# Half-row weight units of 512 columns, all queries of the first tile ahead of its experts, and a gather released by one head

**Trace summary.** How to read it: one execution, slowest core, us unless ns; L and a number is a source line. 1 busy time by engine, 2 the same in 40 slices (tenths; PEclk the granted TensorE clock), 3 DMA queues, 4 the chain that set the end, 5 groups by cost and what they waited for, 6 DMA issues and landing times.

```text
span 3101.9 us, 39016 instructions
## 1 busy us (share of the span) xinstructions
PE 2396.6 (77%) x13088; PEld 1040.4 (34%) x13088; DVE 1977.8 (64%) x4707; ACT 1271.3 (41%) x3741; POOL 1250.8 (40%) x1064
## 2 busy tenths in 40 slices
PE   6667857899887688778698588887888566667775
PEld 6534425554453244223253144332344111111110
DVE  1455654657736776778646776787744877777644
ACT  1133633349333433663333343584333433333333
POOL 0132333233424343444334443444433455446563
PEclk9788878998998899778698699897889666665666
DMA  7499999998999999999999999999999999999997
GB/s 231 162 381 371 404 386 347 360 393 347 407 366 400 398 408 408 417 390 418 413 397 409 401 406 409 413 421 380 411 400 412 410 422 421 421 393 422 421 421 330
DMA packets 277809, 1203.90 MB, mean 388 GB/s; under 512 B 26600, under 2 KB 144872, under 8 KB 146536
## 3 DMA queue, kind: packets, MB, share of 16 engines
q0 software_dynamic: 147456, 1073.81, 84.6%
q1 hardware_dynamic: 130152, 127.60, 12.5%
HBM read 1199.24 MB, written 2.10 MB: 387 GB/s over the span
## 4 chain that ended last, share of the span: by engine, by line
DMA 44%; PE 36%; DVE 7%; issue 5%; ACT 4%; POOL 3%; SPq 0%; POOLq 0%; DVEq 0%; ACTq 0%
DMA arena<-in_uv,eidx 33%; PE bank L1029 21%; PE acc L1217 14%; DMA unit<-in_w_in 6%; DMA unit<-in_w_query 4%; DVE arena L1015 3%; POOL arena L534 3%; ACT L701 1%; DMA unit<-in_w_out 1%; ACT diag L710 1%; PE heads L1029 1%; ACT L626 1%; ACT wts L704 1%; ACT gelu L701 1%; PE bank L1121 0%
## 5 line engine op out<-in xcount | busy, mean ns | idle before, releaser
L534 POOL DMA_INDIRECT arena<-in_uv,eidx x1024 | 1220.5, 1192 | 1674.8 <-PE acc L1217 1432.5
L1015 DVE CUSTOM_DVE_ANT_0 arena<-arena,h_nat 128x1024 f32<-128x1024 f32 x1024 | 1254.1, 1225 | 870.5 <-DMA arena<-in_uv,eidx 860.3
L1217 PE MATMUL acc<-arena,diag 64*64 64x512 f32 x8192 | 1372.8, 759 | 448.4 <-ACT diag L710 362.3
L701 ACT ACTIVATE gelu<-dots 128x1 f32<-128x1 f32 x1024 | 207.9, 203 | 1408.3 <-DVE dots L1015 1385.3
L1217 PEld LDWEIGHTS acc<-arena,diag 64*64 64x64 f32 x8192 | 257.2, 154 | 1171.5 <-ACT diag L710 883.7
L1029 PE MATMUL bank<-hT,unit 128*128 128x256 f32 (+1 forms) x2400 | 512.6, 363 | 126.9 <-DMA unit<-in_w_in 49.1
L1029 PEld LDWEIGHTS bank<-hT,unit 128*128 128x128 f32 x2400 | 390.4, 201 | 355.4 <-issue 225.2
L710 ACT ACTIVATE diag<-identc,wts 128x64 f32<-128x64 f32 x1024 | 358.8, 350 | 33.3
L704 ACT ACTIVATE wts<-gelu,gate 128x1 f32<-128x1 f32 x1024 | 304.4, 297 | 33.4
L1029 PE MATMUL bank<-unit,hT 128*128 128x256 f32 x896 | 226.9, 396 | 5.5 <-issue 5.3
L1029 PEld LDWEIGHTS bank<-unit,hT 128*128 128x128 f32 x896 | 164.2, 193 | 110.9 <-issue 91.0
(11 more groups left out here) (127 smaller groups left out, 1331.9 us busy)
## 6 DMA issues: line engine op xcount, KB each, us to landing
unit<-in_w_in SPq DMA_DIRECT2D x55, 1024.0 KB
unit<-in_w_query SPq DMA_DIRECT2D x40, 1024.0 KB
unit<-in_w_out SPq DMA_DIRECT2D x20, 1024.0 KB
arena<-in_uv,eidx POOLq DMA_INDIRECT x1024
x<-in_x SPq DMA_DIRECT2D x4, 512.0 KB, 9.6
out<-hT SPq DMA_DIRECT2D x4, 512.0 KB, 5.4
gain<-in_norm_g SPq DMA_DIRECT2D x2, 512.0 KB
wsp<-in_w_spatial SPq DMA_DIRECT2D x2, 256.0 KB
```

The costliest lines, as they stand in the source:

```text
L534: nc.gpsimd.indirect_dma_start(arena[:, n % NBUF, :], None, uv, bass.IndirectOffsetOnAxis(ap=eidx[:, seq % 2, j:j + 1], axis=0)).then_inc( ...
L701: nc.scalar.activation(gelu[:, group], dots[:, group], ACT.Gelu_apprx_tanh).then_inc(s_ge, GROUP)
L1015: V.tensor_tensor_reduce(out=uu, in0=uu, in1=h_nat[:, seq % 3, :], scale=1.0, scalar=0.0, op0=ALU.mult, op1=ALU.add, accum_out=dots[:, n % ...
L1217: ins = nc.tensor.matmul(acc[rows][cols * HALF:(cols + 1) * HALF, :], diag[own, n % NBUF, :], arena[own, n % NBUF, D + f * 512:D + (f + 1) ...
```

**Old kernel.**

- median of 3 runs: 3100.65 us (3096.69 to 3102.29)
- profiled execution: 3103.59 us, span 3101.9 us
- TensorE busy / VectorE / ScalarE / GpSimd: 77% / 64% / 41% / 40%
- mean granted TensorE clock: 0.809
- expert rows: 1024 gathers: 1073.81 MB, packets 84.6% of the 16 DMA engines' span
- weights and the rest: 127.60 MB, packets 12.5%
- weight units of 1 MB: 55 input, 40 query, 20 output projection
- all DMA: 1203.90 MB, mean 388 GB/s

**Reference program.**

```python
def peer_ffn(h, w_query, sub_keys, expert_u, expert_v):
    q = (ht @ w_query).reshape(T, PEER_HEADS, D_KEY)          # 8 heads, 256 wide
    s1 = einsum('thd,kd->thk', q[..., :D_HALF], sub_keys[0])  # 128 keys a half
    s2 = einsum('thd,kd->thk', q[..., D_HALF:], sub_keys[1])
    v1, i1 = top_k(s1, 16); v2, i2 = top_k(s2, 16)
    sc, ci = top_k(v1[..., :, None] + v2[..., None, :], 16)   # of 256 pairs
    e_idx = i1[ci // 16] * N_KEYS + i2[ci % 16]
    gate = softmax(sc)
    # for every token, its 8 * 16 experts:
    a = einsum('chkd,cd->chk', expert_u[e_idx], x)
    out = einsum('chk,chkd->cd', gelu(a) * gate, expert_v[e_idx])
```

**Modification.** Most weight units become 512 columns by half of the rows (512), still 1 MB, in pieces of 2 KB; only the three convolution inputs keep 256 columns by all rows. A product of 512 columns therefore takes two units and fills two banks: first the upper half of the rows into both, then the lower half. The scores leave the ring of four banks and go to the two banks of the attention heads, with semaphores of their own. All steps of the first pass, its eight query products among them, now stand ahead of the first slot, and the next pass spreads over slots 0 to 84. The first chunk's routing numbers the experts of its first head before the second head's top-k begins, and GpSimd gathers the first 16 slots after that. The masking of the spatial weights on GpSimd, which waits for the layer's constants, moves from before the first norm's root to behind the gating root; some loads of constants and of `x` move behind the first weight units. The experts' sums are added to `x` after the second slot of the next tile in place of the fifth.

```diff
 COLS = 256
+PAIR = 512
...
 ACT_LAG, DVE_LAG, POOL_LAG = 5, 5, 10
-ADD_AT = 4
+ADD_AT = 1
 NORM_STEPS = 12
+FIRST_WINDOW = 84
 P_STEP, PV_STEP, OUT_STEP, AT_STEP, ATT_TAIL = 2, 4, 5, 6, 7
 
...
-    units = list(IN) + [("O", f) for f in range(N_OUT)] + [("QY", c) for c in range(NQ)]
+
+    units = [("G", 0, 0), ("G", 0, 1), ("CC", 0, None), ("CI", 0, None), ("CB", 0, None)]
+    units += [(name, 0, half) for name in "VQK" for half in range(2)]
+    units += [("O", f, half) for f in range(0, N_OUT, 2) for half in (1, 0)]
+    units += [("QY", c, half) for c in range(0, NQ, 2) for half in range(2)]
     NU = len(units)
+    HALVES = len([u for u in units if u[0] != "O" and u[2] == 0])
+
...
         order += [("T2", i, f) for i in range(nt) for f in range(2)]
-        order += [("QY", 0)]
-        for c in range(1, NQ):
-            order += [("QY", c), ("SC", c - 1)]
-        return order + [("SC", NQ - 1)]
+        return order + [("QY", c) for c in range(NQ)]
 
     place, at = {}, 0
     for p in range(NP):
...
     def tail_steps(nt):
-        return 3
+        return 2 * unit_steps(nt) + 2
+
+
+    def scores_at(p):
+        return 2 * unit_steps(len(passes[p][1])) - 2 if p else 1
+
+    def take_at(p):
+        return 2 * unit_steps(len(passes[p][1])) - 2 if p else 2
...
-            return 0, 20
         if p == 1:
-            return 20, first_slot(1) - 23
+            return 0, FIRST_WINDOW
         if p == 2 and len(passes[1][1]) == 1:
-            return pace(1)[1], first_slot(2) - 20
+            return FIRST_WINDOW, first_slot(2) - 20
         return first_slot(p - 1), first_slot(p) - 20
 
-    step_table = []
-
     def steps_done(n):
 
-        total = 0
-        for p in range(NP):
+        total = pass_steps(0)
+        for p in range(1, NP):
             a, b = pace(p)
-            lo = OPEN if p == 0 else 0
-            total += lo + (pass_steps(p) - lo) * min(max(n + 1 - a, 0), b - a) // (b - a)
+            total += pass_steps(p) * min(max(n + 1 - a, 0), b - a) // (b - a)
         return total + max(n + 1 - first_slot(NP - 1), 0)
 
     def due(n):
-        return steps_done(n) if n >= 0 else OPEN
+        return steps_done(n) if n >= 0 else pass_steps(0)
 
 
     def route_at(r):
...
-        return (12, 2) if r == 1 else (first_slot(p) + 27 * (c - 1) + (5 if p == 0 else 0), 1)
+        return (3, 2) if r == 1 else (first_slot(p) + 27 * (c - 1) + (5 if p == 0 else 0), 1)
...
-                sp.dma_start(wring[n % UNITBUF][:], src).then_inc(s_unit[n % UNITBUF], 16)
+                    w, o = w_in, {"G": O_G, "CC": O_C + 2 * CW, "CI": O_C, "CB": O_C + CW, "V": O_V, "Q": O_Q, "K": O_K}[name]
+                width = COLS if half is None else PAIR
+                rows = slice(0, DC) if half is None else slice(half * DC // 2, (half + 1) * DC // 2)
+                sp.dma_start(wring[n % UNITBUF][:].rearrange("p (c n) -> p c n", n=width),
+                             w[l, :, rows, o + f * COLS:o + f * COLS + width]).then_inc(s_unit[n % UNITBUF], 16)
 
             def load_forget(p):
...
-                            for t in range(TILES):
-                                if t not in passes[0][1]:
-                                    load_x(t)
+                for k, key in enumerate(units):
+                    load_unit(p, *key)
+                    if p == 0 and k == 0:
+                        sp.dma_start(bf[:], b_forget.rearrange("l h -> h l"), allow_slow_non_contiguous=True).then_inc(s_const, 16)
+                        sp.dma_start(mixg[:], mix_g.rearrange("l p c -> p l c")).then_inc(s_const, 16)
+                        sp.dma_start(bsp[:], b_spatial.rearrange("l p g -> p l g")).then_inc(s_const, 16)
...
+                            if t not in passes[0][1]:
+                                load_x(t)
 
             sp.wait_ge(s_h, first_seq[NP])
...
@@ -499,6 +529,10 @@
                     for e in range(unit_steps(nt)):
                         if (name, e) == ("CC", 1):
                             inverse_roots(gr[:, 0:nt * GG])
+                            if opens_layer(p):
+                                pool.wait_ge(s_layer, 16 * 3 * (l + 1))
+                                nc.gpsimd.affine_select(out=wsp[:], in_=wsp[:], compare_op=ALU.is_ge, fill=0.0, base=0,
+                                                        pattern=[[0, GG], [1, P]], channel_multiplier=-1).then_inc(s_mask, 1)
                         yield 1
                 yield from idle(4 + 3 * (nt * H + ATT_TAIL - 1))
                 inverse_roots(rm)
...
-            advance(work, OPEN, count)
+            advance(work, pass_steps(0), count)
             for n in range(NSLOTS):
                 advance(work, due(n - POOL_LAG) - count[0], count)
                 seq, j = n // SLOTS, n % SLOTS
-                if j % CS == 0:
-                    pool.wait_ge(s_idx, chunk_no(seq, j // CS) + 1)
+                if j % CS == 0 and n:
+                    pool.wait_ge(s_idx, HC * (chunk_no(seq, j // CS) + 1))
+                elif n in (0, K):
+
+                    pool.wait_ge(s_idx, n // K + 1)
...
-                            copy_out(qy[:, c % 2, 0:2 * N], p, "QY", c)
-                        if p == 0 and (c, e) == (QUERY_AT, 2):
-                            gate_exp(0, 0)
+                    ins.then_inc(s_taken, 1)
+
+                last = 2 * unit_steps(nt) - 1
+                for c in range(0, NQ, 2):
+                    for e in range(last + 1):
+                        if c and e - take_at(p) in (0, 1):
+                            take_scores(c - 2 + e - take_at(p))
+                        if e >= last - 1:
+                            k = c + e - last + 1
+                            copy_out(qy[:, k % 2, 0:2 * N], p, "QY", k)
                         yield 1
                 for e in range(tail_steps(nt)):
-                    if e == 1:
-                        take_scores(NQ - 1)
+                    if e == 0 and p == 0:
+                        gate_exp(0, 0)
+                    if e - take_at(p) in (0, 1):
+                        take_scores(NQ - 2 + e - take_at(p))
                     yield 1
 
...
-                    yield from topk_head(seq, c * HC + k, k)
+                if chunk_no(seq, c) == 0:
+
+                    yield from topk_head(seq, 0, 0)
+                    yield from expert_numbers(l, seq, c, 0, 1)
+                    yield from topk_head(seq, 1, 1)
+                else:
+                    for k in range(HC):
+                        yield from topk_head(seq, c * HC + k, k)
                 step(V.tensor_copy(dn, top[:, :, 0]))
                 V.tensor_tensor(top, top, dn.unsqueeze(2).broadcast_to([P, HC, K]), ALU.subtract).then_inc(s_gexp, 1)
                 yield 1
-                yield from expert_numbers(l, seq, c)
+                yield from expert_numbers(l, seq, c, 0 if chunk_no(seq, c) else 1, HC)
                 dve.wait_ge(s_sc, chunk_no(seq, c) + 1)
                 step(V.tensor_reduce(dn, top, AX.X, ALU.add))
                 step(V.reciprocal(dn, dn))
...
+                    for _ in routing(l, 0, 0):
+                        pass
+                yield from idle((NQ - 4) * unit_steps(nt) + tail_steps(nt))
 
             def add_experts(seq, t):
                 dve.wait_ge(s_used, (seq + 1) * SLOTS)
...
                             done += 1
                             if done == total:
-                                is_full(ins, p, name, f)
+                                is_full(ins, p, name, 0)
                             if part(done, total, unit_steps(nt)):
                                 yield done
+
+                def pair(name, f):
+
+                    keys = together(name, f, nt)
+                    bs = [wait_free(pe, p, *key) for key in keys]
+                    groups = 1 if token_major(name) else 2
+                    done, total = 0, len(keys) * groups * DC
+                    for half in range(2):
+                        w = wait_unit(pe, p, name, f, half)
+                        for k, b in enumerate(bs):
+                            for j in range(groups):
+                                for c in range(half * DC // 2, (half + 1) * DC // 2):
+                                    wc = w[:, c - half * DC // 2, :]
+
+                                    start, stop = c == 0 and j == 0, c == DC - 1 and j == groups - 1
+                                    if token_major(name):
+                                        ins = mm(b[:], hT[:, c, k * P:(k + 1) * P], wc, start, stop)
+                                    else:
+                                        ins = nc.tensor.matmul(b[:, j * N:(j + 1) * N], wc[:, (2 * k + j) * P:(2 * k + j + 1) * P],
+                                                               hT[:, c, 0:N], start=start, stop=stop, skip_group_check=True)
+                                    done += 1
+                                    if stop:
+                                        is_full(ins, p, *keys[k])
```

(105 more changed lines are left out.)

188 lines of the change are left out of this document (93 added, 95 removed).

**Forecast.** Outside the opening the 16 DMA engines were taken as the bound. From 3100 us, 25 for the opening, 25 for the pieces and 3 for adding the experts earlier gave 3047 us, between 3008 and 3080.

**After the run.** Faster: a run takes 1.7% less time than it did.

The changed kernel took 3045.11 us (median of 4 runs, 3039.21 to 3054.88) against 3101.47 us; the ratio is 0.9825, with a 95% interval of 0.9800 to 0.9849. That is 56 us less, and 3047 us had been forecast. The profiled execution took 3039.21 us, with a span of 3037.5 us.

A forecast was written before the change was run, and what follows sets the result against it.

The forecast's parts named there:

- The pieces: Weight loading: about 80 of 115 units in 2 KB pieces beside the gather, at 358 GB/s; 25 us less counted.
- The discount for stretches in which TensorE is the limit: Weight loads: 33 us saving cut to 25, since TensorE is busy throughout 560 to 600 us.
- One head releasing the gather: First chunk's routing: second head's top-k (6.2 us) leaves the path, numbering one head saves 2 us; gather starts earlier.
- The first root without the keys: Ahead of the first norm's root: the 7.63 us wait for the keys goes, perhaps 7 us of it gained.
- the opening: Start of the kernel: gather some 15 us earlier plus 10 us from query loads in the DMA hole; 25 us less.
- The hole from 112 to 140: DMA share only 0.35 there; five or six query units competing with the gather load in it, worth 10 us.
- Adding the experts earlier: At a tile's end: adding the experts' sums earlier counts 3 us less.
- The feared side: First dots wait behind eight query products, pairs hold banks, full TensorE loses the gain: 3125 us; chance of slower 0.09.

**Why the forecast of the time held, and which of its steps did not.**

**The cause of the result, as far as it is shown.** Two things together make the 56 us: weights in pieces of 2 KB, and the order of the work. The pieces act late. From the dot product of VectorE that 256 of the 1024 precede (dot 256) to the end, the kernel before took 2099.2 us and the changed one 2076.5; with all else changed but weights in pieces of 1 KB it was 2100.7. That run took 3057.53 us in all, and one with 2 KB pieces and as many DMAs 3032.14, 25 us less; against the changed kernel's 3045.11 the difference is 12 us, with intervals that meet. The order acts early. Dot 256 came at 1002.7 us before and at 961.0 after, and with 1 KB pieces still at 958.5, so what is won up to there does not hang on the pieces. With the order taken back (mask ahead of the first root, two heads ahead of the gather, queries in the first 20 slots, second pass to slot 105, experts added after the fifth slot) and only the units and the place of some constant loads left changed, the kernel took 3084.12 us, so the order is worth 39 us of the 56, as a group; the units gained 12 to 17 us there.

**The pieces: 25 us were counted, 12 to 25 were measured.** The forecast read a fixed cost per packet out of 312 GB/s for 1 KB pieces against 415 GB/s for rows of 8 KB, and put 2 KB pieces at 358 GB/s; the changed kernel's opening shows 351 GB/s (284 GB/s at a share of 0.81). Two packets of 1 KB cost 9.6 ns more than one of 2 KB, and over some 51,000 pairs on 16 engines that is 31 us; the stretch behind dot 256 shows 24 of them. The Trainium skill, DMA: Bandwidth & Descriptors, section Why small descriptors are slow (HBM only), names a fixed overhead of about three cycles for every packet. The traces agree that there is a fixed part, and its size here is the 9.6 ns. The discount for stretches in which TensorE is the limit was right in kind.

**One head releasing the gather: 8 us were counted, about 3 were found at the first dot.** The forecast took the start of the gather as the start of the experts. It starts 12.5 us earlier (127.6 us), but the first dot starts only 7 us earlier (139.2), because all eight query products now stand ahead of it until 138.0 us and the first gate comes behind them. With both heads routed before the gather, it started 6.3 us later; there the gate was ready at 137.2 us and the first dot waited for its row until 139.9. That run took 3039.01 us, not more than the changed kernel's 3045.11.

**The first root without the keys: 7 us were counted; the opening did gain 10, but alone they did not reach the end.** With the mask back ahead of the root, the first gather started 10 us later, at 137.9 us, and the first dot 10.2 us later. Dot 256 was 1.0 us behind, and the run took 3040.11 us. With the whole order of before, a first dot 14.7 us later than with the queries and the windows alone taken back was 27 us late at dot 256. These are single traces, and from the first dot to dot 256 four traces with nearly the same order of work took 808 to 838 us. That the pacing behind the opening decides what an earlier start is worth is therefore not shown.

**The hole from 112 to 140: it was filled, but not by the queries alone, and nothing clear was gained.** The DMA share there went from 0.35 to 0.91. With the queries spread again it was still 0.83, as the gathers, which started there at 126.0 us, fill it too; with both heads routed before the gather it was 0.88, as query weights fill it; with the whole order of before it was 0.52. So either part covers for the other, where the forecast added them up. With the queries spread 13 us of idle DMA time came between the first dot and dot 105, dot 256 came 7.7 us later, and the run took 3046.22 us. Its interval, 0.9785 to 0.9902, is 36 us wide, so it cannot tell the forecast's 10 us from nothing.

**Adding the experts earlier: mis-sized.** 3 us were counted for it; with the addition after the fifth slot alone put back, the stretch from dot 256 to the end was 9 us longer (2085.6 in place of 2076.5 us), with TensorE waiting 59.0 us for it behind 1000 us in place of 25.3. The whole run was not slower (3037.27 us), so the total does not show this price. The addition and the pieces seem to need each other: with the late addition the 2 KB units gained 11 us behind dot 256 (2088.4 us with the order taken back, 2099.2 before), and with 1 KB pieces and the early addition nothing was gained there (2100.7).

**Left out of the sum: the window of the second pass.** It now ends at slot 84, which leaves the third pass, with two tiles, 21 more slots. With 105 slots the DMA engines stood idle 16 us from dot 84 to dot 192 in place of 6, but the kernel was 20 us ahead at dot 84. The run took 3052.77 us, 8 us more than the changed kernel, with intervals that meet.

**The feared side came in one part only.** The first dots do wait behind all eight query products. TensorE, full from 560 to 600 us in both kernels, did not hand back the gain: the DMA share there rose from 0.88 to 1.02, and idle DMA time from dot 84 to dot 192 fell from 18 to 6 us.

The pieces were about the right size, and the opening was not: 25 us were counted for it, the first dot came 7 us earlier, and 35 us were gained from there to dot 256, where the sum had no term but a share of the pieces. That the two came out alike, within 2 us in all, is luck. Alone, the head, the root, the queries and the addition each cost at most 1 us when they were taken back, the window 8, and together 39. Part of this may be scatter, and in the hole one part covers for the other; the rest stays open.

**What to carry to other kernels.**

Where the DMA engines are the limit, count packets as well as bytes: the time of a packet at two sizes in the trace gives an estimate of its fixed part (9.6 ns here), and pieces of twice the size save that part for every pair. An earlier first transfer is a gain only if the first consumer is also earlier; follow the chain to the first use. Parts of an order that each cost nothing when they are undone alone can be worth much together (39 us here), so undo them as a group before calling them idle. Compare traces in a stretch where the executions of one kernel agree.

**What was not expected of the hardware.**

The granted TensorE clock in the dense work of the third pass differs between executions, and with it the time that this work takes. In the run with 2 KB pieces and two DMAs for each unit (the control):

```profile
580.00:620.00 40.00, 38.46 (x214) 16.02 (x213) 35.46 (x90) 31.30 (x74) 17.64 (x15) 0.91 1.01 403
620.00:660.00 40.00, 38.54 (x137) 13.64 (x136) 20.76 (x51) 31.48 (x66) 10.72 (x10) 0.63 0.80 310
660.00:700.00 40.00, 40.00 (x131) 14.88 (x131) 18.64 (x47) 22.61 (x44) 7.30 (x7) 0.54 0.56 198
```

In the run with the experts added after the fifth slot, the same stretches:

```profile
580.00:620.00 40.00, 36.70 (x217) 15.90 (x219) 30.75 (x78) 29.30 (x66) 17.63 (x16) 0.99 1.02 416
620.00:660.00 40.00, 39.92 (x225) 15.90 (x218) 33.46 (x82) 38.61 (x80) 16.68 (x14) 0.97 1.00 407
660.00:700.00 40.00, 37.92 (x247) 16.70 (x247) 27.82 (x64) 34.86 (x80) 21.01 (x17) 0.96 0.94 362
```

TensorE is busy almost throughout in both, but in the control, after a full stretch at 0.91, its clock falls to 0.63 and 0.54, most of the time at the lower of its two levels, 1.2 GHz. It then gets through 131 products in 40 us in place of 247. From 640 to 700 us GpSimd's gathers wait 44.9 us for TensorE's expert products, which free the buffers, in place of 28.6, and the DMA share falls to 0.56. From dot 128 to dot 192 that profile took 218 us and the other 184. The run with both heads routed before the gather shows the same: 0.50 from 640 to 680 us, at a share of 0.69. Why the clock fell in these executions and not in the others is open. Such differences are of the size by which the runs of one kernel lie apart here (6 to 42 us), and parts of less than some 8 us could not be told from the medians.

Two DMAs of 512 KB for each unit were faster than one of 1 MB, 3032.14 against 3045.11 us. Why was not tested. The first gather, at 122.8 us in place of 127.6, does not show a cause, as with one DMA for each unit and the later addition it came at 123.1.
